# Sample statistics and LayerNorm parts moved, and the sample's read-outs two units at a time on four column groups

**Profiler page.** The page is one execution under the profiler, slowest core; times in us unless marked ns, Lnnn a source line. Parts: engine busy times, 40 slices in busy tenths (PEclk is TensorE's granted clock), DMA queues, the critical chain, the costliest instruction groups (busy, mean ns, idle before and its releaser), DMA issues.

```text
span 1227.9 us, 20800 instructions; the slowest of 8 cores (1217.8 to 1227.9 us)
## 1 busy us (share of the span) xinstructions
PE 1115.3 (91%) x5866; PEld 500.4 (41%) x5866; DVE 774.5 (63%) x1190; ACT 454.6 (37%) x657; POOL 513.7 (42%) x700
## 2 busy tenths in 40 slices
PE   2799998999899998997888999999999999699997
PEld 1344343443344443443333444444444444244443
DVE  1365676666666666664847876755568676355687
ACT  0355554556455554552322234333310233333200
POOL 4265655556555555563321220433331115444322
PEclk9899999999999999998998999999999999799999
DMA  9999786548655676478584449924445637333432
GB/s 131 218 189 235 210 219 184 170 150 210 192 182 161 179 207 183 161 207 224 156 230 173 174 148 169 206 37 75 77 88 179 118 58 113 81 61 66 88 117 107
DMA packets 72205, 188.28 MB, mean 153 GB/s; under 512 B 7120, under 2 KB 15664, under 8 KB 65680
## 3 DMA queue, kind: packets, MB, share of 16 engines
q0 software_dynamic: 8496, 54.66, 27.4%
q1 hardware_dynamic: 46192, 98.73, 26.5%
q10 hardware_dynamic: 17408, 33.56, 7.2%
HBM read 180.57 MB, written 61.01 MB: 197 GB/s over the span
## 4 chain that ended last, share of the span: by engine, by line
PE 65%; DMA 9%; issue 8%; DVE 6%; ACT 5%; POOL 4%; ACTq 1%; SPq 1%; POOLq 0%; DVEq 0%
PE ps L655 17%; PE ps L536 13%; PE ps L622 9%; PE ps L422 6%; PE ps L420 5%; PE ps L432 4%; DMA sb_R<-x 3%; DMA sb_slab<-w 3%; DMA ss<-sb_stu 2%; DVE sb_stu L911 2%; PE ps L503 2%; ACT sb_s1b L714 1%; PE ps L467 1%; ACT sb_on L720 1%; PE ps L403 1%
## 5 line engine op out<-in xcount | busy, mean ns | idle before, releaser
L655 PE MATMUL ps<-sb_XT,sb_slab 128*128 128x512 bf16 x1024 | 235.1, 384 | 13.0 <-ACT sb_gelu L841 10.1
L655 PEld LDWEIGHTS ps<-sb_XT,sb_slab 128*128 128x128 bf16 x1024 | 98.6, 99 | 124.2 <-issue 19.8
L1333 POOL TENSOR_TENSOR sb_YT<-sb_gelu,sb_mixt 128x512 bf16<-128x512 f32 x64 | 81.6, 1275 | 149.9 <-DVE sb_mixt L1127 144.7
L420 PE MATMUL ps<-sb_XT,sb_slab 128*128 128x512 bf16 x512 | 122.5, 383 | 17.9 <-DMA sb_XT<-xT 15.7
L422 PE MATMUL ps<-sb_slab,sb_XT 128*128 128x512 bf16 x512 | 126.7, 392 | 6.2 <-DMA sb_slab<-w 6.2
L432 PE MATMUL ps<-sb_slab,sb_XT 128*128 128x512 bf16 x512 | 122.3, 382 | 0.0
L536 PE MATMUL ps<-sb_slab,sb_gTi 128*128 128x512 bf16 x512 | 118.0, 389 | 0.0
L622 PE MATMUL ps<-sb_slab,sb_XT 128*128 128x512 bf16 x512 | 111.2, 379 | 1.7 <-DVE sb_R L979 1.7
L536 PE MATMUL ps<-sb_slab,sb_YT 128*128 128x512 bf16 x512 | 111.2, 379 | 0.0
L1226 POOL TENSOR_TENSOR sb_gt<-sb_on,sb_sg 128x512 bf16<-128x512 f32 x64 | 81.2, 1268 | 69.6 <-ACT sb_on L720 49.8
L714 ACT ACTIVATE sb_s1b<-sb_stu 128x1024 bf16<-128x1024 f32 x64 | 67.6, 1057 | 107.4 <-DVE sb_stu L911 107.4
(11 more groups left out here) (150 smaller groups left out, 1823.8 us busy)
## 6 DMA issues: line engine op xcount, KB each, us to landing
sb_slab<-w POOLq DMA_DIRECT2D x47, 1024.0 KB, 13.9
sb_stu<-st SPq DMA_DIRECT2D x64, 512.0 KB, 4.5
ss<-sb_stu ACTq DMA_DIRECT2D x64, 512.0 KB, 5.1
gscr<-sb_gTo SPq DMA_DIRECT2D x64, 128.0 KB, 4.5
sb_gTi<-gscr SPq DMA_DIRECT2D x16, 512.0 KB, 5.2
sb_R<-x SPq DMA_DIRECT2D x16, 512.0 KB, 5.3
x1scr<-sb_R SPq DMA_DIRECT2D x16, 512.0 KB, 3.0
sb_R<-x1scr SPq DMA_DIRECT2D x16, 512.0 KB, 4.1
```

Of the source, the lines that this page charges most:

```text
L420: ins = pe.matmul(pt, col[s % 6][:, i, k, :], XT[:, b, k, :], start=(k == 0), stop=(k == 7))
L655: ins = pe.matmul(pt, col[sl % 6][:, t, k, :], XT[:, 2 * hf + bl, k, :], start=(k == 0), stop=(k == 7))
L1333: pool.tensor_tensor(YT[:, 4 * u[1] + u[2], 512 * u[3]:512 * u[3] + 512], gelu[q % 3][:], mixt[q % 2][:], ALU.mult).then_inc(yt_pool, 1)
```

**Old kernel.**

| | before |
|---|---|
| time, median of 3 | 1228.54 us |
| profiled execution | 1229.52 us |
| span of its slowest core (core 6) | 1227.9 us |
| spans of the 8 cores | 1217.8 to 1227.9 us |
| TensorE (PE) busy | 1115.3 us, 91% |
| VectorE (DVE) busy | 774.5 us, 63% |
| GpSimd (POOL) busy | 513.7 us, 42% |
| ScalarE (ACT) busy | 454.6 us, 37% |
| chain that ended last | PE 65%, DMA 9%, issue 8%, DVE 6%, ACT 5% |

**Computes.**

```python
def _retention_block(q, k, v, s0, lg):          # per chunk of 128 tokens; one token for the sample
    scores = jnp.einsum('bihd,bjhd->bhij', q, k) * decay[None]
    o = jnp.einsum('bhij,bjhe->bihe', scores, v)
    o = o + jnp.einsum('bihd,bhde->bihe', q, s0) * cross[None, :, :, None]
    s1 = jnp.exp(L * lg)[None, :, None, None] * s0 + jnp.einsum('bjhd,bjhe->bhde', k_dec, v)
    return o, s1

# mixer: o is normalised per head (mean, variance over 512), times gn_gain, times silu(gate), @ w_out
# gMLP mixer:
    u, v, g = jnp.split(x @ w_in, 3, axis=-1)
    u = jax.nn.gelu(u, approximate=False)
    v = _layer_norm(jax.nn.gelu(v, approximate=False), ln_g, ln_b)
    mixed = jnp.einsum('gij,bcjgd->bcigd', ws, vc) + jnp.transpose(b_s[:, :chunk])[None, None, :, :, None]
    y = u * mixed.reshape(B, L, MLP_WIDTH).astype(x.dtype) * jax.nn.silu(g)
    return y @ w_out, v
# each layer i:
    xp = _layer_norm(ALPHA * xp + fp, ln_gain[i], ln_bias[i])
    xs = _layer_norm(ALPHA * xs + fs, ln_gain[i], ln_bias[i])
```

**Patch.** Seven places change.

- Read-outs: two units at a time in every second step, their four matmuls on four groups of 32 array columns; before, one unit in each step on two groups. The sum of a head's read-out now has four parts, so ScalarE copies three of them and VectorE makes three additions.
- The sum stands behind the ropes of the head's first step, and the statistics stand in the next step behind the masked scores; before, both stood ahead of the ropes. The bank SPOS is free again after the statistics instead of after the normalised output.
- Tiles R0 and R1 change places with R2 and R3; the loads of R0 and R1 are issued in the step before the last group, those of R2 and R3 in its first step.
- In the last group the first part of a tile's LayerNorm stays ahead of the retention state's update, its second part goes behind the statistics of the step, and the bf16 cast goes behind other ScalarE work.
- The sample's gating, output projection, transposition and the spatial weights' set-up come one to three tiles later (tc 6, 8, 11, 10 become 7, 10, 14, 11).
- The sample's v projection in the second half comes ahead of the last of four column slabs, on bank Z; its gelu and statistics are put between those of the prompt.
- The last tile's second LayerNorm part and its store are done in two halves.

The diff, cut to its core (GpSimd's and SyncE's positions follow):

```diff
-        R = [at(f"R{i}", p0 + 4096 * i, [128, D], F32) for i in range(4)]
+        R = [at(f"R{i}", p0 + 4096 * ((i + 2) % 4), [128, D], F32) for i in range(4)]
...
-        lgb = at("lgb", p0, [NS, D], F32)
-        lbb = at("lbb", p0 + 4096, [NS, D], F32)
-        gvs = at("gvs", p0 + 8192, [NS, 2048], F32)
+        lgb = at("lgb", p0 + 8192, [NS, D], F32)
+        lbb = at("lbb", p0 + 12288, [NS, D], F32)
+        gvs = at("gvs", p0, [NS, 2048], F32)
...
+        spo2 = u4[0:NS, :, :].rearrange("p a b -> p (a b)")
+        spo3 = sqk[0:NS, :]
...
-                    'spos': son_act, 'fl': fl_act, 'set': set_dve}[k]
+                    'spos': smv_dve, 'fl': fl_act, 'set': set_dve}[k]
...
-            def read_out(w):
+            def read_outs(w):
                 h, u = divmod(w, NS)
                 if u == 0:
                     take(('spos', h), SPOS)
                     pe.wait_ge(qTm_dve, h + 1)
-                pe.wait_ge(s1_act, w + 1)
-                for dt in range(2):
-                    ins = pe.matmul(bank[SPOS][32 * dt:32 * dt + NS, :], qTm[h % 2][:, dt, u, :], s1b[w % 2][:, dt, :],
-                                    start=(u == 0), stop=(u == NS - 1))
-                ins.then_inc(spos_full, 1)
+                pe.wait_ge(s1_act, w + 2)
+                for j in range(2):
+                    for dt in range(2):
+                        lo = 64 * j + 32 * dt
+                        ins = pe.matmul(bank[SPOS][lo:lo + NS, :], qTm[h % 2][:, dt, u + j, :], s1b[(w + j) % 2][:, dt, :],
+                                        start=(u == 0), stop=(u == NS - 2))
+                    ins.then_inc(spos_full, 1)
...
-                        if g > 0:
-                            read_out(g - 1)
+                        if g > 0 and g % 2 == 0:
+                            read_outs(g - 2)
...
-                    read_out(NG - 1)
-                if tc == 6:
+                    read_outs(NG - 2)
+                if tc == 7:
                     sample_gated(3)
-                if tc == 8:
+                if tc == 10:
                     pe.wait_ge(strn_dve, strn_no[('g', 3)] + 1)
                     sample_out(0, gTs, 12, RING + (PO,))
-                if tc == 11:
+                if tc == 14:
                     take(('strn', 'x', 0), Z)
                     pe.wait_ge(sxb_act, 1)
                     transposes(Z, xsb, 8, NS, strn_full)
-                if tc == 10:
+                if tc == 11:
...
+                    if hf == 1 and s == 3:
+                        pe.wait_ge(strn_dve, strn_no[('x', 0)] + 1)
+                        sample_proj(take(('sp', 4), Z),
+                                    [lambda k, sl=sl: row8[sl % 6][:, k, :] for sl in range(32, 36)], [None, None, None, sp_full])
...
-                act.activation(spo, bank[SPOS][32:NR, :], AF.Copy).then_inc(spo_act, 1)
+                act.activation(spo, bank[SPOS][32:NR, :], AF.Copy)
+                act.activation(spo2, bank[SPOS][64:64 + NS, :], AF.Copy)
+                act.activation(spo3, bank[SPOS][96:96 + NS, :], AF.Copy).then_inc(spo_act, 1)
...
-                        if n == NU and c > 0:
-                            x1_bf16(c - 1)
...
+                    if n == NU and c > 0:
+                        x1_bf16(c - 1)
...
+                        if hf == 1 and s == 3 and j < 4:
+                            if j == 0:
+                                act.wait_ge(sp_full, 5)
+                                act.wait_ge(r_st[2], 16 * 6)
+                                act.wait_ge(r_st[3], 16 * 6)
+                            act.activation(gvs[:, j * 512:(j + 1) * 512], bank[home[('sp', 4)]][32 * j:32 * j + NS, :], AF.Gelu).then_inc(sp_act, 1)
...
+            summed = {}
+            def sample_sum(h):
                 dve.wait_ge(spo_act, h + 1)
                 if h > 0:
                     dve.wait_ge(son_act, h)
-                m = step(dve.tensor_tensor(spo, spo, bank[SPOS][0:NS, :], ALU.add))
+                step(dve.tensor_tensor(spo, spo, bank[SPOS][0:NS, :], ALU.add))
+                m = step(dve.tensor_tensor(spo2, spo2, spo3, ALU.add))
                 dve.wait_ge(dve_seq, m)
+                summed[h] = step(dve.tensor_tensor(spo, spo, spo2, ALU.add))
+            def sample_stats(h):
+                dve.wait_ge(dve_seq, summed[h])
                 stats([spo], [sstt[:, 0, :]])
                 dve.bn_aggr(smvt[:, 0:2], sstt[:, 0:1, :]).then_inc(smv_dve, 1)
...
+            def centred(k):
                 if k == 0:
                     dve.wait_ge(lnb_ld, 32)
                 elif k == 16:
                     dve.wait_ge(lnb_ld, 64)
-                layer_norm(R[k % 4][:], lmvt[k % 4][:], lnb[:, 0, :], lnb[:, 1, :], (lmv_dve, k + 1), (lrstd_pool, k + 1), ln_dve)
+                r = R[k % 4][:]
+                dve.wait_ge(lmv_dve, k + 1)
+                centred_at[k] = step(dve.scalar_tensor_tensor(r, r, lmvt[k % 4][:, 0:1], lnb[:, 0, :], ALU.subtract, ALU.mult))
+            def scaled(k):
+                r = R[k % 4][:]
+                dve.wait_ge(dve_seq, centred_at[k])
+                dve.wait_ge(lrstd_pool, k + 1)
+                dve.scalar_tensor_tensor(r, r, lmvt[k % 4][:, 2:3], lnb[:, 1, :], ALU.mult, ALU.add).then_inc(ln_dve, 1)
+            def normal(k):
+                centred(k)
+                if k < 31:
+                    scaled(k)
+                    return
+                dve.wait_ge(dve_seq, centred_at[k])
+                dve.wait_ge(lrstd_pool, k + 1)
+                for i in range(2):
+                    r = R[k % 4][:, i * 512:(i + 1) * 512]
+                    dve.scalar_tensor_tensor(r, r, lmvt[k % 4][:, 2:3], lnb[:, 1, i * 512:(i + 1) * 512], ALU.mult, ALU.add).then_inc(ln_dve, 1)
...
+                        if n % 4 == 1 and n > 4 and c == 1:
+                            sample_stats(n // 4 - 1)
                         if n == NU and c > 0:
-                            normal(c - 1)
+                            centred(c - 1)
                         state(g)
...
-                    if n % 4 == 1 and n > 4 and c == 0:
-                        sample_stats(n // 4 - 1)
+                        if n == NU and c > 0:
+                            scaled(c - 1)
...
                         rope(n, ib)
+                        if n % 4 == 1 and n > 4 and c == 0:
+                            sample_sum(n // 4 - 1)
...
+                            if hf == 1 and 1 <= j < 5:
+                                dve.wait_ge(sp_act, 20 + j)
+                                m = step(dve.bn_stats(sstt[:, j - 1, :], gvs[:, (j - 1) * 512:j * 512]))
+                            if hf == 1 and j == 5:
+                                dve.wait_ge(dve_seq, m2)
+                                dve.bn_aggr(smvt[:, 0:2], sstt[:]).then_inc(smv_dve, 1)
+                            m2 = m
...
+                        load_R(0)
+                        load_R(1)
                         load_ln(0)
+                    if n == NU and c == 0:
+                        sp.wait_ge(po_full, 4 * (NU - 1))
                         load_R(2)
                         load_R(3)
...
-                    store_R(k)
+                    if k < 31:
+                        store_R(k)
+                for i in range(2 if hf else 0):
+                    sp.wait_ge(ln_dve, 32 + i)
+                    sp.dma_start(out=do['y'][15 * 128:16 * 128, i * 512:(i + 1) * 512], in_=R[3][:, i * 512:(i + 1) * 512]).then_inc(r_st[3], 16)
```

More of the change, by code:

```diff
@@ L624, in tensor_program @@
                         ins.then_inc(v_full, 1)
[L625 to L628, removed]
                 def mix(u):
@@ L798, in scalar_program @@
                     sample_normal(3)
-                if tc == 8:
+                if tc == 10:
                     sample_out_half(0)
-                if tc == 10:
+                if tc == 13:
                     act.wait_ge(sln_dve, 1)
@@ L957, in sample_q @@
                                   dmk[:].unsqueeze(1).to_broadcast([128, 2, NS, NS]), ALU.mult).then_inc(qTm_dve, 1)
-            def sample_stats(h):
+            summed = {}
+            def sample_sum(h):
                 dve.wait_ge(spo_act, h + 1)
@@ L991, in layer_norm @@
                 dve.scalar_tensor_tensor(r, r, mv[:, 2:3], bias, ALU.mult, ALU.add).then_inc(done, 1)
-            def normal(k):
+            centred_at = {}
+            def centred(k):
                 if k == 0:
@@ L1061, in vector_program @@
                     m = step(dve.tensor_scalar(blcol[:], blcol[:], 0.5, None, ALU.mult))
-                if tc == 11:
+                if tc == 12:
                     dve.wait_ge(dve_seq, m)
                     dve.wait_ge(sp_st, 16 * H)
-                if 11 <= tc < 15:
-                    i = (tc - 11) // 2
+                if 12 <= tc < 16:
+                    i = (tc - 12) // 2
                     dve.wait_ge(set_full, i + 1)
-                    for gi in (2 * (tc - 11), 2 * (tc - 11) + 1):
```

(26 more changed lines are left out.)

**Forecast.** TensorE was taken to bound almost all of the kernel, through its time per step and its waits. Gains of 9 + 10 + 3 + 4 + 3 + 3 = 32 us from 1228.5 gave 1196.5, predicted as 1197 us, range 1185 to 1211 us.

**After the run.** The kernel now needs 1.0% less time.

The changed kernel takes 1214.85 us (median of four runs, 1214.42 to 1216.17) against 1228.94 us for the kernel before on the same chip: a ratio of 0.9896, 95% interval 0.9874 to 0.9918. By the medians it is 14.1 us faster, by the ratio about 13 us, in both cases about 1%, where 31.5 us were forecast, and it lies above the forecast range of 1185 to 1211 us.

What follows compares the result with a forecast made beforehand.

Steps and rivals of the forecast that it cites:

- Read-outs: Sample read-outs: a pair on four column groups costs about one single, 32 of 64 disappear; some 9 us if TensorE-bound.
- R0 and R1: Start of the last unit: loading R0 and R1 earlier removes the 8.4 us wait and about 1.4 us of lower clock; 10 us.
- LayerNorm in two parts: LayerNorm split around the state update: about 3 us gained.
- Head boundaries: Masked scores at three head boundaries still wait behind a sum grown to three additions; 1 us off each 4.1 us wait, 3 us.
- Tile stage: VectorE's 12.04 us wait for R tile 5 remains, TensorE only waits elsewhere, at bank Z; later set-up with halved store about 3 us.
- Sample's v: The 2.9 us wait for the sample's gelu goes, with 1.5 us of clock: 4 us.
- The stop behind the gain and bias chain: The 10.1 us wait behind the sample's gain and bias chain moves along unchanged, since the chain starts relative to the up-projections.
- The last store in halves: Halving the last store, counted together with the later set-up matmuls: about 3 us.
- The way that was named for a slower kernel: ScalarE's cast, waiting for a read-out, costs 0.5 us in 32 pairs; later R4, R5 loads eat last unit's gain: about 1238 us.

**Why the prediction was right on the direction and wrong on the size.**

The main cause of the 14.1 us that were measured is the earlier load of R0 and R1 together with the paired read-outs: undoing the first alone lengthened the step behind it from 12.7 to 23.6 us, undoing the second alone lengthened steps 14 to 60 from 381.8 to 389.3 us. Against this the sample's later places in the tile stage (tiles 4 to 15) took back some 6 to 7 us: with them undone alone the kernel took 1207.0 us instead of 1214.9. About half of what is missing against the forecast lies in this one term, for which 3 us of gain were counted together with the halved store, and where the stage became 5.3 us longer. Where two figures stand below, the first is of the slowest core and the second the median of the eight cores.

- **Read-outs, forecast 9 us: right in kind, a little less in size.** Two steps with a paired read-out take 0.4 us less (15.6 instead of 16.0 us from step 54 to 56), and the pairing is worth 7.5 or 7.0 us over steps 14 to 60. Ahead of that no gain can be read: on the slowest cores the changed kernel had won 1.7 us by step 6 and 0.3 by step 14, and the cores of one kernel differ by 4 to 7 us there. The condition of the forecast, that TensorE sets the pace, does not hold in that stretch: on the slowest core VectorE waited 7.1 us for state tiles around 85 to 130 us, where it had waited 2.7. The Trainium skill, "TensorEngine Tiling (Array Packing)", section "Key Properties", states that different tiles of the array can load weights and run matmuls in parallel; the trace agrees, with 0.32 us to the next projection for four matmuls on four column groups as for two on two.
- **R0 and R1, forecast 10 us: right in kind, 8.8 or 6.9 us in size.** Step 60 to 61 fell from 21.5 to 12.7 us, and undoing it alone cost 10.9 or 8.1 us. In every kernel with the early load the step takes 12.4 to 12.7 us on all cores. The lower clock that the forecast counted went too: before, the granted clock was 0.50, the 1.2 GHz level, from 571.5 to 578.3 us, around the end of TensorE's 8.4 us wait at 575.3 us; after, it stays at 1.00 from 555 to 590 us.
- **LayerNorm in two parts, forecast 3 us: near it, but not shown alone.** The last two steps fell by 2.4 us (26.6 to 24.2). No run undoes this part by itself, and one paired read-out lies in these steps too: with single read-outs they took 24.8 us.
- **Head boundaries, forecast 3 us: wrong, nothing came.** TensorE waits 4.2 us for the masked scores as it waited 4.1. The forecast counted that the ropes now run while ScalarE copies, and that three additions cost more than one, and took 1 us from each wait. It missed that the third addition, with both inputs in SBUF, runs beside GpSimd's gating product: it took 1.76, 1.69 and 1.70 us there and 0.68 us after the last head, where GpSimd was idle. On all eight cores it took 1.69 to 1.77 us at each of the three boundaries. By this count the extra 1 us is the 1 us of the forecast; no run moved the product away from the addition. Without the additions in three heads these three steps took 27.4 instead of 37.3 us. The Trainium skill, "GPSIMD Engine Reference", section "Specifications", lists GpSimd's SBUF interfaces as shared with VectorE, with contention by VectorE instructions that have two SBUF inputs; the pair of durations here agrees.
- **Tile stage, the step that failed most.** The forecast said that the wait for R tile 5 would remain and that TensorE would only wait elsewhere, at bank Z; it put this at no cost and booked a gain for the later set-up matmuls. The first half is right: loading R tile 5 ahead of the last gated stores brought 1205.5 us, with TensorE's wait at bank Z down from 10.9 to 2.0 us. The second half, that the new places cost nothing, is wrong: they cost 7.0 or 5.7 us. One tile later the gating's transposes stand in bank Z behind those of tile 4, whose copy on ScalarE comes only after tile 5's cast; TensorE stops at 625.5 us and goes on at 636.5 with the wait for R tile 5 inside it, while at the old place it stops 4.0 us for GpSimd's product ahead of tile 6's projection and then runs on through tile 7's. The gating alone put back recovered 4.7 of the 7.0 us, or 4.5 of 5.7. Later, VectorE reads the sample's output projection only behind tile 10's residual and LayerNorm, so the next use of its bank waits 2.2 us; at the old place it reads it ahead of its tile's own residuals, and no such wait shows.
- **Sample's v, forecast 4 us: 2.4 or 1.0 us.** No run undoes this part alone, and on the eight cores the second layer takes 309.4 to 312.8 us before and 310.0 to 311.0 after, so 1 us is the safer figure. The 2.9 us wait went, and with it the lower clock behind it (0.50 from 1018.6 to 1022.0 us before, 1.00 from 990 to 1030 us after), but four more statistics on VectorE stand ahead of its gate products, for which TensorE now waits 1.5 us. The stop behind the gain and bias chain does move along, but not unchanged: 11.1 us after 10.1, and on the eight cores 10.8 to 12.4 after 9.5 to 10.8.
- **The last store in halves: nothing.** From the last residual to the end it takes 8.8 us in both kernels.
- **The way that was named for a slower kernel did not occur.** All 64 waits of ScalarE's casts end with VectorE's state update and none with a read-out, and the pairs save their 0.4 us.

Not settled: 1 us of the gain without additions, by the medians of the cores, lies in the tile stage, and why is open.

**What to carry to other kernels.**

When work is moved to a later place on a shared bank, look at what stands in that bank ahead of it there and when its reader runs in that reader's own order of work: a wait for data can swap for a longer wait for the bank. Before a load is called the limit, look whether it waits in its queue behind a store that needs other results; moving one load ahead of two such stores and the transfers around them was worth about 8 us here, with nothing computed faster. Count a small operation on a loaded engine by its whole length, whatever its number of partitions (16x512 additions take 0.67 us each), and see what GpSimd does beside it.

**What the runs showed of the hardware.**

An addition of two SBUF tiles of 16x512 took 0.68 us alone and 1.69 to 1.77 us while GpSimd ran a 128x512 product that began up to 0.1 us ahead of it, on all eight cores and at all three boundaries. The product took 1.26 us each time; in this order VectorE is the one that is held.

Around a wait of 4.2 us at a boundary the granted clock was 0.83 over 10 us: it stood at 0.50, the 1.2 GHz level, for 3.4 us behind the wait. With the wait cut to 1.15 us it stayed at 1.00, the 2.4 GHz level. The eight projection matmuls right behind took 2.81 us in the first case and 1.89 us in the second, and the step behind the boundary about 8.0 and 6.8 us. So a wait of this length cost about 1.2 us more in the work behind it.
